# The first doubling step of a block inverse, moved one slot earlier in a software pipeline

## What was changed

The first doubling step's products (`t_level(pe, c, 0)`) go from slot 4 to slot 3 on TensorE, behind `t_u`, the products with the inverse of the half step d, and ahead of `t_bonus`. Its masking on VectorE (`v_level(dve, c, 0)`) goes from slot 4, where it stood behind the state update, to slot 3, behind `v_norm` and `v_kk`. The loads and the second half of the step stay where they are.

```diff
                 if o == 2:
                     t_bkt(pe, c)
-                if o == 4:
+                if o == 3:
                     t_level(pe, c, 0)
...
                     v_mask(dve, c)
                     v_at(dve, c)
                     v_wc(dve, c)
-                if o == 4:
-                    v_level(dve, c, 0)
...
                 if o == 3:
                     v_norm(dve, e)
                     v_kk(dve, e)
+            if c is not None and o == 3:
+                v_level(dve, c, 0)
+            if e is not None:
                 if o == 4:
                     v_a(dve, e)
```

## What the kernel has to compute

```python
def step(S, inp):
    r_t, w_t, k_t, v_t, a_t, b_t = inp
    Sa = jnp.einsum('bhvk,bhk->bhv', S, a_t)
    S = S * w_t[:, :, None, :] + Sa[..., None] * b_t[:, :, None, :] + v_t[..., None] * k_t[:, :, None, :]
    y = jnp.einsum('bhvk,bhk->bhv', S, r_t)
    return S, y
...
S, ys = lax.scan(step, S0, xs)
```

## Where the time went without the edit

| | before |
|---|---|
| median of 3 runs | 3454.22 us |
| the profiled execution | 3450.46 us, span 3448.7 us |
| TensorE busy | 3337.6 us (97%) |
| VectorE, ScalarE, GpSimd busy | 1737.0, 1272.8, 825.3 us |
| TensorE's granted clock, mean | 0.985 |
| loads `t<-inv_t` and `tt<-inv_t`: issue to landing | 2.4 us (median) |
| products of `t_level` (L1260) | 1024, first at 887.3 us, last at 2446.2 us |

### Its profile

How to read it: one execution, slowest core, us unless ns; L and a number is a source line. 1 busy time by engine, 2 the same in 40 slices (tenths; PEclk the granted TensorE clock), 3 DMA queues, 4 the chain that set the end, 5 groups by cost and what they waited for, 6 DMA issues and landing times. The chain is left out here.

```text
span 3448.7 us, 61607 instructions
## 1 busy us (share of the span) xinstructions
PE 3337.6 (97%) x26008; PEld 3257.9 (94%) x26008; DVE 1737.0 (50%) x2316; ACT 1272.8 (37%) x1453; POOL 825.3 (24%) x1428
## 2 busy tenths in 40 slices
PE   8999999999999999999999989999986999999997
PEld 7999999998999999899999989999986999999997
DVE  7222222214656555666665556666533544555654
ACT  5000000112454444455544454655432333433432
POOL 0000000001343443344344335444500013003012
PEclk9999999999999999999999999999997999999999
DMA  5212112114443445544344444544534455554563
GB/s 186 76 61 75 64 68 75 61 71 129 133 134 119 131 141 143 153 128 139 116 134 141 141 141 139 154 145 135 170 120 148 169 174 171 184 198 164 202 204 132
DMA packets 325958, 463.01 MB, mean 134 GB/s; under 512 B 218546, under 2 KB 274354, under 8 KB 293940
## 3 DMA queue, kind: packets, MB, share of 16 engines
q1 hardware_dynamic: 315748, 433.68, 40.2%
q10 hardware_dynamic: 9936, 25.40, 1.9%
HBM read 395.21 MB, written 63.79 MB: 133 GB/s over the span
## 5 line engine op out<-in xcount | busy, mean ns | idle before, releaser
L141 ACT ACTIVATE w_hi<-w_raw 128x2048 fp32r<-128x2048 f32 x294 | 562.9, 1915 | 1531.8 <-PE fr_acc L386 665.2
L791 PE MATMUL st_acc<-x_hi,w_hi 128*128 128x384 f32 (+1 forms) x2688 | 914.1, 340 | 20.3 <-PEq L99 8.4
L791 PE MATMUL st_acc<-x_lo,w_hi 128*128 128x384 f32 (+1 forms) x2688 | 883.1, 329 | 0.0
L791 PE MATMUL st_acc<-x_hi,w_lo 128*128 128x384 f32 (+1 forms) x2688 | 882.6, 328 | 0.0
L146 DVE TENSOR_TENSOR w_lo<-w_raw,w_hi 128x2048 fp32r<-128x2048 f32 x295 | 688.5, 2334 | 327.5 <-ACT w_hi L141 327.4
L791 PEld LDWEIGHTS st_acc<-x_hi,w_hi 128*128 128x128 f32 x2688 | 511.3, 190 | 30.2 <-issue 10.9
L791 PEld LDWEIGHTS st_acc<-x_hi,w_lo 128*128 128x128 f32 x2688 | 511.4, 190 | 2.5
L791 PEld LDWEIGHTS st_acc<-x_lo,w_hi 128*128 128x128 f32 x2688 | 510.3, 190 | 0.0
L357 DVE TENSOR_TENSOR fr_stage<-fr_acc,rstd 128x768 f32<-128x768 f32 x31 | 29.7, 958 | 520.5 <-PE fr_acc L386 520.5
L1219 POOL TENSOR_TENSOR outer<-blocks 32x14 f32<-32x14 f32 (+6 forms) x476 | 178.1, 374 | 474.7 <-DMA blocks<-inv_a 440.0
L1962 PE MATMUL tl_acc<-x_hi,w_hi 128*128 128x384 f32 (+1 forms) x768 | 251.6, 328 | 28.2 <-PEq L99 26.8
(11 more groups left out here) (251 smaller groups left out, 5514.9 us busy)
## 6 DMA issues: line engine op xcount, KB each, us to landing
w_raw<-in_w_in SPq DMA_DIRECT2D x200, 1024.0 KB, 5.1
w_raw<-in_w_proj SPq DMA_DIRECT2D x48, 1024.0 KB, 4.9
w_raw<-in_w_out SPq DMA_DIRECT2D x48, 1024.0 KB, 4.9
z<-fr_stage ACTq DMA_DIRECT2D x33, 546.0 KB, 2.7
z<-st_stage SPq DMA_DIRECT2D x64, 192.0 KB, 5.5
tl_gate<-z SPq DMA_DIRECT2D x64, 192.0 KB, 2.5
zrk<-z SPq DMA_DIRECT2D x68, 128.0 KB, 5.3
tl_xr<-in_xT SPq DMA_DIRECT2D x32, 192.0 KB, 2.4
```

What stands on the lines that cost most here:

```text
L141: self.nc.scalar.activation(self.wh[s][:, :], self.raw[s][:, :], ACT.Copy).then_inc(self.hi_ready, 1)
L791: mm = pe.matmul(self.acc[s][:, w], wt[n][:, k * P:(k + 1) * P], x[:, k, w], start=(k == 0 and wt is sh.wh and x is sh.xh), stop=(k == KT ...
```

## A guess before measuring

The prediction took TensorE to set the time where the change acts. Waits of 53 + 26 = 79 us, less some 15 us absorbed, left about +64 us: 3518 us, range 3480 to 3560, with chance 0.90 of slower.

## Measured

Change in run time: +2.9%.

The changed kernel took 3554.39 us (median of four runs, 3548.27 to 3558.42) against 3453.43 us for the kernel before: a ratio of 1.0289, 95% interval 1.0271 to 1.0307, so 101 us slower. The profiled execution has a span of 3546.5 us against 3448.7 us.

The account below looks back on a forecast made before the run.

Parts of the forecast that it names:

- TensorE sets the time in this phase and pays a new wait in full: Where the change acts, TensorE runs almost without a gap; waits added to its queue cost fully, waits removed from other engines give nothing.
- 2.5, 2.7, 0 and 3.2 us: TensorE's predicted waits in four half steps, from reaching the bonus product's place until the second load of `tt` lands.
- every half step's loads depend on TensorE's own products at its head: The chain to the loads starts from TensorE's products in each half step, so one stall does not shorten the next.
- 2.2 us for each of the 24 with wide pieces of the stream: Predicted TensorE wait before the moved products in each of 24 half steps with wide pieces, 53 us in all.
- 3.2 us for each of the last 8 with narrower ones: Predicted wait in the last 8 half steps, whose narrower pieces let TensorE arrive sooner; 26 us in all.
- some 15 us should be absorbed: Part of the 79 us of waits taken up by TensorE's short waits elsewhere and queues draining during the stall.
- the sum of 64 us: Predicted net loss: 79 us of waits less some 15 us absorbed, giving 3518 us.
- the change takes nothing useful out of the fifth slot: Taking the products out of the fifth slot gives back nothing; neither TensorE nor what it feeds waited there for long.
- about 10 us: In the fifth slot, TensorE was said to reach the products this long after the loads of the inverse landed.
- The rival: SyncE and DMA engines catch up while TensorE stands, most stalls vanish: about 3456 us; chance of within 0.2% was 0.07.

## Looking back

### Why the prediction was right in its direction and in range, and low by a third

The main cause of the measured outcome is that TensorE, which sets the time, reaches the moved products before the inverse that they read has been loaded. In the changed kernel it waits for these loads 24 times, 67.5 us in all. Behind each longer wait TensorE's clock is at its lower level for a while, and the work there runs slower until the clock is back: the busy time of the same matmuls rose by 35.9 us. Together that is 103 us; other idle time shrank by 5.6 us, and the span of the profiled execution grew by the remaining 97.8 us. When the moved products read something that needs no load, with everything else in its new place, the kernel took 3451.85 us, 0.9988 of the time before (0.9973 to 1.0003).

Point by point:

- That TensorE sets the time in this phase and pays a new wait in full was right: of 67.5 us of new waits only 5.6 us came back as idle time saved elsewhere. The kernel without the wait shows it from the other side: there is no loss left.
- The waits were read off the trace of before, by holding the landing of the last load against the start of the product that stands where the moved ones were to go. For four half steps that gave 2.5, 2.7, 0 and 3.2 us; measured were 2.17, 2.72, 0 and 3.35 us. The reason given for why they last, that every half step's loads depend on TensorE's own products at its head, fits the waits, which go on to the last half step (4.31 us); no run tested it by itself.
- For the other 28 half steps the prediction did not read on. It took 2.2 us for each of the 24 with wide pieces of the stream and 3.2 us for each of the last 8 with narrower ones, 53 + 26 = 79 us; measured were 44.5 + 23.0 = 67.5 us. The 2.2 us lie above the mean of its own three wide samples (1.7 us) and above the 1.9 us measured. Read in the same way, the trace of before gives 40 and 22 us for the two kinds, 62 us in all. Single half steps are then off by 0.3 us on average and by 1.7 us at most (6.7 us read, 8.46 us measured).
- The step that failed is the next one: that "some 15 us should be absorbed", which took the sum from 79 to 64 us. Only 5.6 us were absorbed, and the sum lacked the clock altogether, a term of the other sign. With the waits filled by products that nobody reads, TensorE was held up by about 80 us and the kernel was only 74 us slower than before, with the mean granted clock at 0.985; with the waits left idle it was 101 us slower at a clock of 0.972. What idling adds beyond the waits' length is therefore about 101 - 67.5 = 33 us, near the 35.9 us by which the busy time rose.
- That the sum of 64 us for the idle time nearly met the 61.9 us measured is luck: its waits were 11.5 us too long and its deduction 9.4 us too large. That the range held is luck in part: 3554 us lies 6 us below its upper end, and the 33 us of the clock were not among its terms.
- That the change takes nothing useful out of the fifth slot was right: with the moved products in the fourth slot and no wait there, nothing was gained (0.9988, with 1 inside the interval). The loads had landed well before TensorE reached the products in the fifth slot, though less evenly than the "about 10 us" of the prediction: 2.7 to 17 us, median 8 us. VectorE's half of the change does not matter either: with only TensorE's half made, the kernel took 3559.5 us (ratio 1.0286), with 70.0 us of the same wait.
- The rival, that queues drain while TensorE stands and the loads come in time, did not happen: 8 half steps had no wait, the other 24 did.

The Trainium skill (TensorE: Matmul & The Clock Gate, section "HAM oscillation — how this bites in real kernels") describes a kernel that waits for a DMA in every round, loses the fast clock in every such wait, and pays half of the time at the slow clock. The trace agrees on the first part for the longer waits: each of the 18 of 1.75 us and more was followed by a fall to the lower clock, none of the 6 of 1.22 us and less. On the second, half of the 199 - 103 = 96 us that were added at the lower level is 48 us, an estimate by that page; the busy time rose by 35.9 us. Some 13 us of the time at the lower level fell into the waits themselves, where nothing ran, and the work behind a wait took less than twice as long: the bonus product 1.22 us for 0.70 us.

### What to carry to other kernels

Before work is moved earlier in the queue of the engine that sets the time, take from the trace of before when its last operand lands in each repetition and when the queue gets to the new place: the difference, summed, is the wait that is bought. Here four samples hit it within 0.4 us, but stretching them to 32 half steps gave 79 us, where reading all 32 gives 62 us and 67.5 us were measured: the waits run from 0 to 8.5 us, so read every repetition. On TensorE add the clock: here 67.5 us of waits cost another 33 us. And serving an engine that does not set the time sooner, as VectorE here, changed nothing that could be measured.

### What the runs showed of the hardware that was not expected

- TensorE's clock fell behind waits as short as 1.75 us, and often only when the work had begun again: at the wait of 2.17 us the granted clock was 1.00 in the wait and 0.57 in the 4 us behind it, where the bonus product took 1.22 us instead of 0.70 us. Extra products in the place of the wait, writing to a corner of a bank that nobody reads, kept the clock up: the mean was 0.985 with them and 0.972 with the waits left idle.
- A plain float32 product of 128x128 by 128x128 is recorded as two matmuls, 1180 records for 590 products, and held TensorE for about 0.23 us (2 x 0.116 us) rather than the 0.115 us that had been assumed for it. The trace of before had shown it already: the bonus product is one matmul in the kernel and stands there as x2.
